# Last projection of a hybrid decoder: two blocks of columns interleaved by tile, block 4's residual loaded ahead, last tile stored in two halves

## What was changed

The tiles of the third and fourth block run in one mixed order (LASTS), which ends with tiles 5, 6 and 7 of the fourth block. SyncE fetches the nine pieces of h1 for the fourth block into nine buffers of their own right after those of the second block. The sum over the first three blocks is formed for one tile at a time, just before the tile's last addition. Tile 7 is scaled in parts: VectorE multiplies its first three blocks by g_final early, ScalarE then scales the first two blocks and VectorE the last two, and each half has a store of its own. All stores of y go from GpSimd's queue to SyncE's.

```diff
+        hpc = [A.at(R3 + 2048 * i, [128, 512], F32) for i in range(9)]
...
+        LASTS = [(2, 0), (2, 1), (2, 2), (2, 3), (2, 4), (2, 5), (3, 0), (3, 1), (2, 6), (3, 2), (3, 3), (2, 7), (3, 4), (2, 8), (3, 8), (3, 5), (3, 6), (3, 7)]
+        OBS = [(0, s) for s in range(9)] + [(1, s) for s in range(9)] + LASTS
+        YS = [s for blk, s in LASTS if blk == 3]
...
 # TensorE
-            for blk in range(1, 4):
-                for s, T in HS:
-                    OB(blk, s, T)
+            for blk, s in OBS[9:]:
+                OB(blk, s, hT(s))
...
 # ScalarE
-            for blk in range(1, 4):
-                for s, T in HS:
+            for blk, s in OBS[9:]:
+                    T = hT(s)
                     SQ3(blk, s, T)
                     if blk == 3:
-                        e.wait_ge(*at("ss3b"))
+                        e.wait_ge(*at("ss3b", s))
...
+            e.wait_ge(*at("hg", 7))
+            e.wait_ge(*at("rs3", 7))
+            act(h2[:, 0:2, 7, :], h2[:, 0:2, 7, :], AF.Copy, scale=rs3[:, 7:8]).then_inc(*done("ya"))
...
 # VectorE
-            for blk in range(1, 3):
-                for s, T in HS:
-                    H2A(blk, s, T)
-            H2A(3, *HS[0])
-            e.wait_ge(*at("ss3", 2, 8))
-            e.reduce_sum(out=ss3b[:], in_=ss3[:, :, 0:3], axis=AX.X).then_inc(*done("ss3s"))
...
-            for s, T in HS[1:]:
-                H2A(3, s, T)
-                Y(*HS[s - 1])
-            Y(*HS[8])
+            def SB(s):
+                e.wait_ge(*at("ss3", 2, s))
+                e.reduce_sum(out=ss3b[:, s:s + 1], in_=ss3[:, s, 0:3], axis=AX.X).then_inc(*done("ss3s", s))
+                e.wait_ge(*at("ss3s", s))
+                e.tensor_scalar(out=ss3b[:, s:s + 1], in0=ss3b[:, s:s + 1], scalar1=1.0 / D, scalar2=EPS, op0=ALU.mult, op1=ALU.add).then_inc(*done("ss3b", s))
+
+            todo = []
+            for blk, s in OBS[9:]:
+                if blk == 3:
+                    SB(s)
+                H2A(blk, s, hT(s))
+                if (blk, s) == (2, 0):
+                    e.wait_ge(*at("gfin"))
+                if todo:
+                    Y(todo.pop(0))
+                if blk == 3:
+                    todo.append(s)
+                if (blk, s) == (3, 8):
+                    gb = gfin[:, 0:1536].rearrange("p (a b) -> p a b", b=512)
+                    tt(h2[:, 0:3, 7, :], h2[:, 0:3, 7, :], gb, ALU.mult).then_inc(*done("hg", 7))
+            e.wait_ge(*at("rs3", 7))
+            e.wait_ge(*at("hg", 7))
+            e.tensor_scalar(out=h2[:, 2, 7, :], in0=h2[:, 2, 7, :], scalar1=rs3[:, 7:8], scalar2=None, op0=ALU.mult)
+            stt(h2[:, 3, 7, :], h2[:, 3, 7, :], rs3[:, 7:8], gfin[:, 1536:2048], ALU.mult, ALU.mult).then_inc(*done("yb"))
...
 # GpSimd: the stores of y are gone; SyncE:
+                    if (blk, s) == (1, 8):
+                        for t, Tt in HS:
+                            e.dma_start(out=hpc[t][:Tt, :], in_=h1s[t * 128:t * 128 + Tt, 1536:2048]).then_inc(*dma("hp3", t))
+            for s in YS[:-1]:
+                e.wait_ge(*at("y", s))
...
+                    e.dma_start(out=y_o[s * 128:(s + 1) * 128, :].rearrange("p (a b) -> p a b", b=512), in_=h2[:, :, s, :]).then_inc(*dma("yout", s))
...
+            for half, sig in enumerate(("ya", "yb")):
+                e.wait_ge(*at(sig))
+                e.dma_start(out=y_o[896:1024, 1024 * half:1024 * half + 1024].rearrange("p (a b) -> p a b", b=512),
+                            in_=h2[:, 2 * half:2 * half + 2, 7, :]).then_inc(*dma("yout", "last", half))
```

More of the change, by code:

```diff
@@ L317, in build_program, with hT @@
             STEPS.append([todo[sum(per[:s]):sum(per[:s + 1])] for s in range(9)])
+        LASTS = [(2, 0), (2, 1), (2, 2), (2, 3), (2, 4), (2, 5), (3, 0), (3, 1), (2, 6), (3, 2), (3, 3), (2, 7), (3, 4), (2, 8), (3, 8), (3, 5), (3, 6), (3, 7)]
+        OBS = [(0, s) for s in range(9)] + [(1, s) for s in range(9)] + LASTS
+        YS = [s for blk, s in LASTS if blk == 3]
+        def hT(s):
+            return 32 if s == 8 else 128
         H1S_LAST = {}
@@ L1090, in SQ3 @@
                 if blk or s:
-                    e.wait_ge(*at("ss3", *divmod(blk * 9 + s - 1, 9)))
+                    e.wait_ge(*at("ss3", *OBS[OBS.index((blk, s)) - 1]))
                 act(junk3[:T, :], h2[:T, blk, s, :], AF.Square, accum_out=ss3[:T, s, blk:blk + 1]).then_inc(*done("ss3", blk, s))
@@ L1450, in H2A @@
                 e.wait_ge(*at("ob", blk, s))
-                e.wait_ge(*at(f"hpc{m % 3}", blk, s))
-                hp = (hpb if blk else hpa)[m % 3]
+                e.wait_ge(*(at("hp3", 8) if blk == 3 else at(f"hpc{m % 3}", blk, s)))
+                hp = hpc[s] if blk == 3 else (hpb if blk else hpa)[m % 3]
                 if T == 32:
@@ L1489, in vector, with Y @@
             H2A(0, *HS[8])
-            def Y(s, T):
+            def Y(s):
+                T = hT(s)
                 e.wait_ge(*at("rs3", s))
@@ L1495, in Y @@
                     ALU.mult, ALU.mult).then_inc(*done("y", s))
-            for blk in range(1, 3):
-                for s, T in HS:
-                    H2A(blk, s, T)
-            H2A(3, *HS[0])
-            e.wait_ge(*at("ss3", 2, 8))
-            e.reduce_sum(out=ss3b[:], in_=ss3[:, :, 0:3], axis=AX.X).then_inc(*done("ss3s"))
-            e.wait_ge(*at("ss3s"))
-            e.tensor_scalar(out=ss3b[:], in0=ss3b[:], scalar1=1.0 / D, scalar2=EPS, op0=ALU.mult, op1=ALU.add).then_inc(*done("ss3b"))
-            e.wait_ge(*at("gfin"))
-            for s, T in HS[1:]:
-                H2A(3, s, T)
-                Y(*HS[s - 1])
-            Y(*HS[8])
+            def SB(s):
[21 more added lines that the diff above has]
+            stt(h2[:, 3, 7, :], h2[:, 3, 7, :], rs3[:, 7:8], gfin[:, 1536:2048], ALU.mult, ALU.mult).then_inc(*done("yb"))
         def gpsimd(e):
@@ L1566, in gpsimd @@
                 wload(("ob", blk))
[L1567 to L1573, removed]
         def sync(e):
@@ L1650, in sync @@
             e.wait_ge(*at("qu", 3, 2, 3))
[L1651 to L1655, removed]
+            for blk, s in OBS:
+                    T = hT(s)
+                    if blk == 3:
+                        continue
+                    if (blk, s) == (1, 0):
+                        e.wait_ge(*at("pvd", 3, 8))
+                        e.dma_start(out=gfin[:], in_=gfin_d).then_inc(*dma("gfin"))
                     m = blk * 9 + s
@@ L1659, in sync @@
                     e.dma_start(out=(hpb if blk else hpa)[m % 3][:T, :], in_=h1s[s * 128:s * 128 + T, 512 * blk:512 * (blk + 1)]).then_inc(*dma(f"hpc{m % 3}", blk, s))
+                    if (blk, s) == (1, 8):
[3 more added lines that the diff above has]
+                e.wait_ge(*at("y", s))
+                if s < 8:
+                    e.dma_start(out=y_o[s * 128:(s + 1) * 128, :].rearrange("p (a b) -> p a b", b=512), in_=h2[:, :, s, :]).then_inc(*dma("yout", s))
+                else:
+                    e.dma_start(out=ys_o.rearrange("p (a b) -> p a b", b=512), in_=h2[:32, :, s, :]).then_inc(*dma("yout", s))
+            for half, sig in enumerate(("ya", "yb")):
+                e.wait_ge(*at(sig))
+                e.dma_start(out=y_o[896:1024, 1024 * half:1024 * half + 1024].rearrange("p (a b) -> p a b", b=512),
+                            in_=h2[:, 2 * half:2 * half + 2, 7, :]).then_inc(*dma("yout", "last", half))
             e.wait_ge(*at("sfin", 3))
@@ L1664, in sync @@
             e.wait_ge(*at("kwin", 1))
+            e.wait_ge(*at("yout", "last", 1))
         def bank(*key):
```

## The computation

```
o = sink_attention(q, k, v, qpos, kpos, sinks)
o = o * silu(z)
h = h1 + o @ w_out            # 2048 x 2048: the last projection; h1 is the residual stream
y = h * rsqrt(mean(h*h, axis=-1) + 1e-6) * g_final
```

## The kernel as it stood

| what | value |
|---|---|
| time, median of 3 runs | 1411.34 us (1280.41 to 1487.42) |
| the profiled execution's own time | 1280.63 us |
| its span, slowest core | 1279.1 us |
| spans of the 8 cores | 1274.1 to 1279.1 us |
| TensorE busy | 1211.4 us, 95% of the span |
| VectorE busy | 579.9 us, 45% |
| ScalarE busy | 558.1 us, 44% |
| last chain, share of PE | 88% |

### Profiler output for the unedited kernel

One profiled execution on the slowest core, in us unless ns is written; L12 is line 12 of the kernel. 1 busy time (PEld: TensorE's weight loads), 2 busy tenths in 40 slices (PEclk: granted clock), 3 DMA queues, 4 the chain that ended last, 5 costly groups with the idle time before them and its releaser, 6 DMA issues.

```text
span 1279.1 us, 23649 instructions; the slowest of 8 cores (1274.1 to 1279.1 us)
## 1 busy us (share of the span) xinstructions
PE 1211.4 (95%) x8471; PEld 657.1 (51%) x8550; DVE 579.9 (45%) x975; ACT 558.1 (44%) x1143; POOL 93.6 (7%) x126
## 2 busy tenths in 40 slices
PE   2899999999999999999999999999999999999995
PEld 2565675554454455445544444456655555554442
DVE  4464442135414622561366455532256555666236
ACT  6465433245516530752353334422146464766222
POOL 0000010000000100010001111101000000000001
PEclk9999999999999999999999999999999999999998
DMA  9968684442844474575439998646545555435869
GB/s 253 197 135 162 133 109 98 63 59 80 146 67 66 122 132 60 94 160 80 54 99 186 193 196 175 145 66 122 75 60 87 71 67 94 67 61 127 153 138 297
DMA packets 110776, 151.89 MB, mean 119 GB/s; under 512 B 5448, under 2 KB 84872, under 8 KB 108440
## 3 DMA queue, kind: packets, MB, share of 16 engines
q0 software_dynamic: 84016, 88.65, 45.3%
q1 hardware_dynamic: 26360, 61.60, 16.8%
q10 hardware_dynamic: 288, 0.14, 0.0%
HBM read 193.58 MB, written 29.10 MB: 174 GB/s over the span
## 4 chain that ended last, share of the span: by engine, by line
PE 88%; ACT 4%; issue 3%; DMA 3%; DVE 1%; DVEq 0%; SPq 0%; ACTq 0%; POOL 0%; POOLq 0%
PE ps L345 28%; PE ps L703 17%; PE ps L521 9%; PE ps L648 6%; PE ps L408 4%; ACT arena L798 3%; PE ps L440 3%; PE ps L452 2%; PE ps L358 2%; PE ps L346 2%; PE ps L668 2%; DMA sb_wbuf<-w_in_a 2%; PE ps L743 1%; PE ps L716 1%; DMA arena<-xw 1%
## 5 line engine op out<-in xcount | busy, mean ns | idle before, releaser
L1122 DVE TENSOR_TENSOR arena<-ps,arena 128x512 f32<-128x512 f32 (+8 forms) x344 | 194.6, 569 | 463.9 <-PE ps L522 151.1
L345 PE MATMUL ps<-sb_wbuf,arena 128*128 128x512 bf16 x1658 | 381.2, 379 | 4.0 <-issue 1.9
L798 ACT ACTIVATE arena<-arena 128x512 bf16<-128x512 f32 (+9 forms) x363 | 263.7, 750 | 273.2 <-DVE arena L1122 208.3
L798 ACT ACTIVATE arena<-ps 128x512 bf16<-128x512 f32 (+9 forms) x343 | 176.3, 553 | 337.1 <-PE ps L346 102.6
L345 PEld LDWEIGHTS ps<-sb_wbuf,arena 128*128 128x128 bf16 (+1 forms) x1710 | 163.4, 98 | 199.1 <-issue 10.5
L703 PE MATMUL ps<-arena,sb_wbuf 128*128 128x384 bf16 (+1 forms) x1440 | 231.7, 315 | 0.0
L703 PEld LDWEIGHTS ps<-arena,sb_wbuf 128*128 128x128 bf16 x1440 | 138.9, 98 | 83.7 <-issue 13.3
L521 PE MATMUL ps<-arena,sb_wbuf 128*128 128x384 bf16 (+1 forms) x720 | 128.1, 331 | 0.0
L1122 DVE TENSOR_TENSOR arena<-ps,sb_gvec 128x512 bf16<-128x512 bf16 (+4 forms) x142 | 104.9, 777 | 50.1 <-PE ps L359 33.7
L1122 DVE TENSOR_TENSOR arena<-arena 128x1024 bf16<-128x1024 bf16 (+3 forms) x120 | 72.9, 613 | 59.7 <-ACT arena L798 55.0
L648 PE MATMUL ps<-sb_wbuf,arena 128*128 128x512 bf16 x416 | 96.8, 379 | 1.0 <-issue 0.2
(11 more groups left out here) (117 smaller groups left out, 848.5 us busy)
## 6 DMA issues: line engine op xcount, KB each, us to landing
sb_wbuf<-w_in_a POOLq DMA_DIRECT2D x26, 1024.0 KB, 18.1
arena<-xw SPq DMA_DIRECT2D x16, 1024.0 KB, 10.6
sb_wbuf<-w_in_b POOLq DMA_DIRECT2D x16, 1024.0 KB, 16.2
arena<-xw SPq DMA_DIRECT2D x36, 256.0 KB, 7.6
sb_wbuf<-w_in_a POOLq DMA_DIRECT2D x16, 512.0 KB, 21.5
arena<-st_in SPq DMA_DIRECT2D x16, 512.0 KB, 13.6
ssamp<-arena SPq DMA_DIRECT2D x16, 512.0 KB, 2.8
sb_wbuf<-w_out_a POOLq DMA_DIRECT2D x8, 1024.0 KB, 19.9
```

The costliest lines, as they stand in the source:

```text
L345: e.matmul(psum[b][:T, 0:nco], lhsT=xTt[:, k, c0:c0 + T], rhs=wt[:, k, wc:wc + nco], start=k == 0, stop=False)
L798: return e.activation(out=out, in_=in_, func=func, **kw)
L1122: return e.tensor_tensor(out=out, in0=in0, in1=in1, op=op)
```

## A guess before measuring

TensorE was taken to pace the last projection, the final 75 us, with a VectorE and store tail of some 15 us. Earlier work, offset by the weights wait and VectorE's backlog, summed to 0 to 2 us more: about 1281.5 us, range 1276 to 1286.

## On the chip

Change in run time: +0.50%.

The changed kernel takes 1287.96 us (median of 5 runs, 1287.42 to 1404.3) against 1283.07 us for the kernel before (now 5 runs). The ratio, over executions in which no die ran at a lower clock, is 1.0050, with a 95% interval of 1.0038 to 1.0063: slower by half a per cent. The forecast was 1281.5 us in a range of 1276 to 1286, and the measured time lies above it.

A forecast was written before the change was run, and what follows sets the result against it.

The forecast's parts named there:

- That PE would wait for the weights: Start of block 4, last projection: PE asks at 1227.5, weights there about 1229.3, a wait of about 1.8 us.
- That the h1 pieces moved ahead "cost nothing": Before block 4's weights load: the earlier h1 loads fall into a stretch with free DMA time and cost nothing.
- That a wait costs only its length: TensorE at block 4's start: the wait of about 1.8 us shifts PE's end to 1266; no further cost named.
- VectorE's backlog: After block 3's quarter tile (about 1254.6): VectorE has about 18.3 us of work, ending near 1273, 1 us later than before.
- The stores behind PE's end: Kernel's end: tile 6 and tile 7's halves, 2 MB at 346 to 371 GB/s, drain until 1277 to 1279, against about 1276.
- The sum, 0 to 2 us more: Whole kernel: about 1281.5 us against 1280.5 for an undisturbed execution before; chance of staying within 2%: 0.96.
- The rival named in the forecast: Last projection: freer DMA lands weights by 1227.5, stores drain as issued, about 1277 us; no chance of its own given.

## Review

### Why the prediction was wrong

The main cause of the half per cent is that TensorE comes to the fourth block of columns before its weights are there. The new order asks for them after six tiles of the third block, 19.4 us after the load's second half is issued; that half lands 23.7 to 26.8 us after its issue, and PE (TensorE) waits 4.5 to 7.4 us on the eight cores. On the slowest core the wait is 5.3 us and the first tile behind it takes 1.8 us too long: the 7.1 us by which PE ends later. With the wait alone taken away (block 4 multiplying with block 3's weights) the kernel took 1278.13 us, 0.9988 of the time before, against 1.0050 with it; with eight tiles of block 3 ahead instead of six, and all else as in the change, 1.0002.

- **That PE would wait for the weights: right. Its length, 1.8 us: wrong, and this is the step that failed.** Measured: 5.3 us on the slowest core after, a mean of 5.7. One part of the error is that the forecast took the landing of one core, 21.1 us, which was the profile's slowest core by its span but the third quickest at this load. In the same trace the eight cores of before take 19.8 to 24.8 us, with a mean of 22.0; core 3 alone would have given 24.8 less 19.4, or 5.4 us. So a margin has to be held against the worst core, not the one on the page. The other part, the larger one in the mean over the cores, is the next step.
- **That the h1 pieces moved ahead "cost nothing": wrong.** The stretch was mostly free (DMA share 0.20 and 0.16 on the core of the page), but the 2.1 MB were not through when the weights were issued: on the slowest core the load before was in 2.4 us ahead of that issue, and the last piece was issued 2.3 us ahead of it and took over 5 us to land. The engines were at a share near 1 on both sides of the issue, and the mean landing went from 22.0 to 24.8 us. With the pieces not fetched at all (the fourth block's tiles adding a piece of g_final instead), it was 22.7 us and the ratio fell from 1.0050 to 1.0021. So, by the middle values, the pieces are about 0.3 of the 0.5%, the order the rest. The Trainium skill, "DMA: Bandwidth & Descriptors", section "Queues, rings and completion order", says that each DMA engine takes turns between the queues it has work for, a packet at a time. The later landing agrees with that, though no run here shows the turns themselves.
- **That a wait costs only its length: wrong.** After it the granted clock was 0.50, and the first tile took 5.2 us instead of 3.45. The forecast had no term for these 1.8 us; its whole shift of PE's end was the 1.8 us of the wait, and 7.1 us were measured.
- **VectorE's backlog: right in the mechanism and nearly in size.** Forecast was an end 7.0 us behind PE's; it was 6.7 us. Tile 7's early product took 1.73 us against 1.7 forecast.
- **The stores behind PE's end: as forecast.** It had PE end at 1266 and the stores drain until 1277 to 1279, 11 to 13 us, where the kernel before took 11.8 (1264.2 to about 1276): a tail between 0.8 us shorter and 1.2 us longer. From PE's end to the end of the span it took 14.7 us against 14.9 before, and 14.2 us with the wait taken away.
- **The sum, 0 to 2 us more: under its own terms.** Stores that drain until 1277 to 1279 instead of 1276 are 1 to 3 us more, not 0 to 2. With the 7.1 us that PE lost in place of 1.8, the forecast would have read 1281.5 + 5.3 = 1286.8 us, above its range.
- **The rival named in the forecast** (the pieces moved ahead leave the weights a freer DMA, 1277 us) had the sign of the contention the wrong way round: they took DMA time from the weights.

Where the gain went: interleaving does begin the Y passes and the stores earlier, but VectorE pays for it with a product over 1536 columns, a sum for each tile and a Y pass of the small tile among the last tiles, so that it still ends 6.7 us behind PE and the last 3 MB of y are all issued in the last 12.3 us. This is probably why even the kernel without the wait is ahead by 0.12% only. That the tail is bound by VectorE's work is read from the traces; no run took that work out.

### What to carry to other kernels

Before an order is changed so that a prefetched operand is asked for earlier, work out two times from the same start, the ask and the landing, and take the landing from every core: here the ask moved to 19.4 us after the issue, and no core of the kernel before had been quicker than 19.8. A transfer moved into free time ahead of a critical load is best done, not only issued, before that load starts: here the load landed 2.8 us later in the mean. And where PE is to wait for some microseconds, allow for a slow tile behind the wait: all eight cores had one after waits of 4.5 to 7.4 us.

### What was not expected of the hardware

The second half of one and the same load, 512 columns of weights, landed between 19.8 and 24.8 us after its issue on the eight cores of a single execution of the kernel before, with the same program on each and no exchange between them: a spread of 5 us. What makes a core late stays open. A PE idle for 5.3 us had its granted clock at 0.50 when it resumed, and that cost a third as much again as the wait itself. With the fourth block's h1 pieces not fetched, the length of the wait alone did not tell whether that happens: a core that waited 2.6 us had the slow tile (4.9 us), one that waited 3.7 us had not (3.45 us).
